# Three projections take h by the norm's weight, and the mean's factor multiplies their sums

## What was changed

For gate and up in both layers and for the second layer's first projection, the split input is h times the norm's weight, without the factor 1/root(mean). GpSimd adds the squares of h, one matmul by ones sums them behind slab 2 of chunk 0, and the factor (`late`) is ready for chunk 0's sums. Each chunk's sum is multiplied by it on VectorE. For this purpose the first trip of the loops is written out. For the projection, VectorE also builds the normed input in the arena, and x_parts is replaced by it, quarter by quarter, behind the last slabs that read it; the woven products that follow read the normed input. In every lead behind a `Post`, the split of slab 1 moves ahead of the root, and the last quarter's scaling behind it. The core of the diff:

```diff
 # Linear.ahead
+        peeled = 0
+        if self.folded is not None:
+            peeled = 1
+            for g in range(BODY):
+                step(g, None)
+                if g == 1:
+                    self.folded.factor(eng, part)
+                elif part == "low" and self.folded.x is not None and 2 <= g < 6:
+                    self.folded.normed_input(eng, g - 2)
...
+            if self.folded is not None and self.folded.x is not None:
+                self.folded.replace(eng, part, self, g)
 # Linear.dve_epilogue, plain (the projection)
+                nc.vector.tensor_tensor(tmp, ps, tmp, ALU.add).then_inc(core.unscaled.sem, 1)
+                dve.wait_ge(core.unscaled.sem, core.unscaled.base + q + 1 + trip)
+                nc.vector.tensor_tensor(dst, tmp, bcast(self.folded.late, n), ALU.mult).then_inc(free.sem, 1)
 # the other kinds (gate and up)
-        nc.vector.tensor_tensor(tmp, ps, tmp, ALU.add).then_inc(core.summed.sem, 1)
+            nc.vector.tensor_tensor(tmp, ps, tmp, ALU.add).then_inc(core.unscaled.sem, 1)
+            dve.wait_ge(core.unscaled.sem, core.unscaled.base + q + 1 + trip)
+            nc.vector.tensor_tensor(tmp, tmp, bcast(self.folded.late, n), ALU.mult).then_inc(core.summed.sem, 1)
 # Linear.run, TensorE
+                        if self.folded is not None and i is None and g == 2:
+                            self.folded.late_sum(pe)
...
+                if self.folded is not None:
+                    chunk(0, None)
+                    pe.wait_ge(*lead.root.at(lead.first() + 1))
+                    for q in range(1, self.body):
+                        chunk(q, None)
 # Lead
+    def late_sum(self, pe):
+        pe.wait_ge(*self.squares_summed.at(1))
+        m.nc.tensor.matmul(m.ps[:, 7, 0:T], m.const("ones"), self.squared(0)[:, 0, :], start=True, stop=True).then_inc(*self.sums.up())
+    def pool(self, pool):
+        acc = self.squared(0)
+        for q in range(1, 4):
+            pool.wait_ge(*self.squares.at(n + q + 1))
+            done(pool, tt(acc, acc, self.squared(q), ALU.add), m.pool_step)
+        done(pool, tt(acc[:, 0:2, :], acc[:, 0:2, :], acc[:, 2:4, :], ALU.add), m.pool_step)
+        tt(acc[:, 0, :], acc[:, 0, :], acc[:, 1, :], ALU.add).then_inc(*self.squares_summed.up())
+    def factor(self, eng, part):
+        if part == "high":
+            eng.wait_ge(*self.sums.at(n + 1))
+            root_mean(m, m.ps[:, 7, 0:T], self.late, D).then_inc(*self.root.up())
+        else:
+            eng.wait_ge(*self.root.at(n + 1))
+            done(eng, m.nc.vector.reciprocal(self.late, self.late), m.dve_step)
+    def normed_input(self, dve, q):
+        for k in range(4 * q, 4 * q + 4):
+            ins = self.m.nc.vector.scalar_tensor_tensor(self.x[:, k, :], self.m.h[:, k, :], self.weight[:, k:k + 1], self.late,
+                                                        ALU.mult, ALU.mult)
+    def replace(self, eng, part, stream, g):
+        s = g - stream.n_slabs + 4
+        for q in {1: (0, 1), 2: (2,), 3: (3,)}.get(s, ()):
+            at = QUARTERS[q]
+            if part == "high":
+                stream.used(eng, stream.n_slabs - 4 + q)
+                eng.wait_ge(*self.normed.at(q + 1))
+                m.nc.scalar.activation(m.x_hi[:, at, :], self.x[:, at, :], ACT.Copy).then_inc(*self.high.up())
+            else:
+                eng.wait_ge(*self.high.at(4 + q + 1))
+                m.nc.vector.tensor_tensor(m.x_lo[:, at, :], self.x[:, at, :], m.x_hi[:, at, :].bitcast(F32), ALU.subtract)
 # Lead.act
+            if stream is not None:
+                stream.high(act, 1)
             post.scale(act, 2)
-            post.scale(act, 3, 1)
             act.wait_ge(*self.sums.at(1))
             root_mean(m, m.ps[:, 0, 0:T], self.inv[:, 0, :], D).then_inc(*self.root.up())
-            if stream is not None:
-                stream.high(act, 1)
+            post.scale(act, 3, 1)
...
+        if self.late is not None:
+            for q in range(4):
+                act.wait_ge(*self.added.at(q + 1))
+                scale(q)                  # writes x_hi: h times weight
+                square(q)
+            return
 # Lead.dve: x_lo = h * weight - x_hi, one quarter behind the additions to h
+        def weighted_low(q):
+            dve.wait_ge(*self.high.at(q + 1))
+            for k in range(4 * q, 4 * q + 4):
+                ins = nc.vector.scalar_tensor_tensor(m.x_lo[:, k, :], m.h[:, k, :], self.weight[:, k:k + 1],
+                                                     m.x_hi[:, k, :].bitcast(F32), ALU.mult, ALU.subtract)
+            ins.then_inc(*self.ready.up())
```

More of the change, by code:

```diff
@@ L82, in __init__ @@
         self.factor_ready = self.sig("factor_ready")
-        self.cross_copied, self.summed = self.sig("cross_copied"), self.sig("parts_summed")
+        self.cross_copied, self.summed, self.unscaled = self.sig("cross_copied"), self.sig("parts_summed"), self.sig("parts_unscaled")
         self.tmp = self.sb("tmp", [P, 2, CW // P, T])
@@ L292, in step @@
                     self.post.fold(eng)
-        if self.ahead_trips > 0:
-            with eng.Fori(0, self.ahead_trips) as i:
+        peeled = 0
[7 more added lines that the diff above has]
+                    self.folded.normed_input(eng, g - 2)
+        if self.ahead_trips > peeled:
+            with eng.Fori(peeled, self.ahead_trips) as i:
                 for g in range(BODY):
                     step(g, i)
-        for g in range(max(self.ahead_trips, 0) * BODY, self.n_slabs):
+        for g in range(max(self.ahead_trips, peeled) * BODY, self.n_slabs):
             step(g, None)
+            if self.folded is not None and self.folded.x is not None:
+                self.folded.replace(eng, part, self, g)
     def where(self, q, i):
@@ L345, in dve_epilogue @@
         if self.plain():
-            nc.vector.tensor_tensor(dst, ps, tmp, ALU.add).then_inc(free.sem, 1)
-            return
-        nc.vector.tensor_tensor(tmp, ps, tmp, ALU.add).then_inc(core.summed.sem, 1)
+            if self.folded is None:
+                nc.vector.tensor_tensor(dst, ps, tmp, ALU.add).then_inc(free.sem, 1)
+            else:
+                nc.vector.tensor_tensor(tmp, ps, tmp, ALU.add).then_inc(core.unscaled.sem, 1)
+                dve.wait_ge(core.unscaled.sem, core.unscaled.base + q + 1 + trip)
+                nc.vector.tensor_tensor(dst, tmp, bcast(self.folded.late, n), ALU.mult).then_inc(free.sem, 1)
+            return
+        if self.folded is None:
+            nc.vector.tensor_tensor(tmp, ps, tmp, ALU.add).then_inc(core.summed.sem, 1)
+        else:
+            nc.vector.tensor_tensor(tmp, ps, tmp, ALU.add).then_inc(core.unscaled.sem, 1)
+            dve.wait_ge(core.unscaled.sem, core.unscaled.base + q + 1 + trip)
+            nc.vector.tensor_tensor(tmp, tmp, bcast(self.folded.late, n), ALU.mult).then_inc(core.summed.sem, 1)
         if self.kind == "mul":
@@ L366, in run @@
         self.post = post
+        self.folded = lead if isinstance(lead, Lead) and lead.late is not None else None
         self.begin(after)
@@ L405, in chunk @@
                         mm.then_inc(core.slab_used, 1)
+                        if self.folded is not None and i is None and g == 2:
+                            self.folded.late_sum(pe)
                 if lead is not None:
                     lead.pe(pe)
-                if trips:
-                    with pe.Fori(0, trips) as i:
+                if self.folded is not None:
[3 more added lines that the diff above has]
+                        chunk(q, None)
+                peeled = 0 if self.folded is None else 1
+                if trips > peeled:
+                    with pe.Fori(peeled, trips) as i:
                         for q in range(self.body):
@@ L438, in run @@
             core.summed.base += self.total
+        if self.folded is not None:
+            core.unscaled.base += self.total
         if self.kind == "mul":
@@ L1023, with __init__ @@
 class Lead:
-    def __init__(self, m, post, weight, x, shift=None, landed=None, ada=None):
+    def __init__(self, m, post, weight, x, shift=None, landed=None, ada=None, late=None):
         self.m, self.post, self.weight, self.x, self.shift, self.landed, self.ada = m, post, weight, x, shift, landed, ada
+        self.late, self.squares_summed = late, m.sig("squares_summed")
         self.inv = m.tmp[:, 1, 0:2, :]
@@ L1065, in pe @@
             return
+        if self.late is not None:
+            if self.ada is not None:
+                ada_part(1)
+            return
         for q in range(4):
@@ L1071, in pe @@
             ada_part(1)
+    def late_sum(self, pe):
+        m = self.m
+        pe.wait_ge(*self.squares_summed.at(1))
+        m.nc.tensor.matmul(m.ps[:, 7, 0:T], m.const("ones"), self.squared(0)[:, 0, :], start=True, stop=True).then_inc(*self.sums.up())
+    def pool(self, pool):
+        m, n, tt = self.m, self.first(), self.m.nc.gpsimd.tensor_tensor
+        acc = self.squared(0)
```

(57 more changed lines are left out.)

## The program it belongs to

```python
def rms_norm(x, w):
    xf = x.astype(jnp.float32)
    y = xf * lax.rsqrt(jnp.mean(xf * xf, axis=-1, keepdims=True) + NORM_EPS)
    ...                                   # times w

for l in range(2):
    u = rms_norm(h, norm_pre_mix[l])
    p = u @ w_in[l]                       # split by columns into the four groups
    ...
    h = h + rms_norm(mixed, norm_post_mix[l])
    u = rms_norm(h, norm_pre_ffn[l])
    ffn = (silu(u @ w_ffn_gate[l]) * (u @ w_ffn_up[l])) @ w_ffn_down[l]
    h = h + rms_norm(ffn, norm_post_ffn[l])
```

## The kernel as it stood

| | value |
|---|---|
| median of three runs | 4196.0 us |
| profiled execution, own time | 4190.33 us |
| its span | 4188.5 us |
| TensorE (PE) busy | 3723.1 us, 89% |
| VectorE (DVE) busy | 2038.7 us, 49% |
| ScalarE (ACT) busy | 1763.3 us, 42% |
| GpSimd (POOL) busy | 1663.8 us, 40% |
| granted TensorE clock, mean | 0.945 |

### Profiler output for the unedited kernel

The page is one execution under the profiler, slowest core; times in us unless marked ns, Lnnn a source line. Parts: engine busy times, 40 slices in busy tenths (PEclk is TensorE's granted clock), DMA queues, the critical chain, the costliest instruction groups (busy, mean ns, idle before and its releaser), DMA issues. The chain is left out here.

```text
span 4188.5 us, 60600 instructions
## 1 busy us (share of the span) xinstructions
PE 3723.1 (89%) x25774; PEld 3305.2 (79%) x25774; DVE 2038.7 (49%) x1984; ACT 1763.3 (42%) x1711; POOL 1663.8 (40%) x663
## 2 busy tenths in 40 slices
PE   7788888799999998787888799999998889979988
PEld 6787787688888887676878688888887788878777
DVE  4545532555555555544533555554555433244454
ACT  4415333544443444415343544444445324544433
POOL 0425555399990000324556299993000124540000
PEclk9999999899999999998989899999999979999999
DMA  5413334477774554413334477775554623335543
GB/s 169 140 52 107 113 116 142 153 231 238 235 238 171 181 190 131 141 52 96 106 118 131 138 238 234 240 235 176 191 181 159 201 63 106 121 103 186 165 151 121
DMA packets 380589, 655.51 MB, mean 157 GB/s; under 512 B 14912, under 2 KB 191952, under 8 KB 379504
## 3 DMA queue, kind: packets, MB, share of 16 engines
q1 hardware_dynamic: 365488, 598.24, 43.7%
q0 software_dynamic: 14912, 54.53, 3.8%
HBM read 645.37 MB, written 6.29 MB: 156 GB/s over the span
## 5 line engine op out<-in xcount | busy, mean ns | idle before, releaser
L213 PE MATMUL ps<-x_parts,w_hi 128*128 128x512 f32 x6160 | 2195.5, 401 | 120.7 <-ACTq L419 43.1
L184 ACT ACTIVATE w_hi<-weight_ring 128x2048 fp32r<-128x2048 f32 (+1 forms) x564 | 1065.8, 1890 | 1627.2 <-PE ps L214 1085.9
L214 PE MATMUL ps<-x_parts,w_lo 128*128 128x256 f32 x6160 | 1734.7, 282 | 0.0
L213 PEld LDWEIGHTS ps<-x_parts,w_hi 128*128 128x128 f32 x6160 | 1171.2, 190 | 418.9 <-issue 53.0
L192 DVE TENSOR_TENSOR w_lo<-weight_ring,w_hi 128x2048 fp32r<-128x2048 f32 x392 | 959.7, 2448 | 1073.7 <-ACT w_hi L184 1073.7
L192 POOL TENSOR_TENSOR w_lo<-weight_ring,w_hi 128x2048 fp32r<-128x2048 f32 (+1 forms) x172 | 792.5, 4611 | 1432.0 <-ACT w_hi L184 1431.9
L214 PEld LDWEIGHTS ps<-x_parts,w_lo 128*128 128x128 f32 x6160 | 1177.0, 191 | 0.0
L538 PE MATMUL ps<-x_parts,w_hi 128*128 128x256 f32 x2592 | 791.0, 305 | 138.7 <-POOL w_lo L192 76.2
L539 PE MATMUL ps<-x_parts,w_hi 128*128 128x256 f32 x2592 | 754.6, 291 | 0.0
L540 PE MATMUL ps<-x_parts,w_lo 128*128 128x256 f32 x2592 | 753.3, 291 | 0.0
L538 PEld LDWEIGHTS ps<-x_parts,w_hi 128*128 128x128 f32 x2592 | 519.5, 200 | 173.5 <-POOL w_lo L192 94.8
(11 more groups left out here) (389 smaller groups left out, 2639.5 us busy)
## 6 DMA issues: line engine op xcount, KB each, us to landing
weight_ring<-in_w_in SPq DMA_DIRECT2D x212, 1024.0 KB, 5.2
weight_ring<-in_w_ffn_gate SPq DMA_DIRECT2D x88, 1024.0 KB, 5.3
weight_ring<-in_w_ffn_up SPq DMA_DIRECT2D x88, 1024.0 KB, 5.3
weight_ring<-in_w_ffn_down SPq DMA_DIRECT2D x88, 1024.0 KB, 5.2
spare<-in_w_ada POOLq DMA_DIRECT2D x96, 512.0 KB, 4.4
weight_ring<-in_w_out SPq DMA_DIRECT2D x32, 768.0 KB, 4.8
weight_ring<-in_w_out SPq DMA_DIRECT2D x24, 1024.0 KB, 5.1
weight_ring<-in_w_br_a SPq DMA_DIRECT2D x8, 1024.0 KB, 5.1
```

What stands on the lines that cost most here:

```text
L184: core.nc.scalar.activation(core.w_hi[:, g % 2, at], core.ring[:, (self.start + g) % RING, at], ACT.Copy)\
L213: mm(out, hi, core.x_parts[:, x, :, :].rearrange("p a t -> p (a t)"), start=first, stop=False)
L214: return mm(out[:, 0:T], lo, core.x_hi[:, x, :], start=False, stop=last)
```

## Forecast, written ahead of the run

The prediction took TensorE to bound the kernel where the change acts. Its terms, -38 + 26 + 3 + 3 + 2.5 = about -3 us, less one for a colder TensorE, gave 4194 us, range 4178 to 4210.

## Timing with the edit

The kernel now needs 0.6% more time.

The changed kernel took 4217.34 us (median of six runs) beside 4192.84 us for the kernel before in the same comparison: ratio 1.006, 95% interval 1.0046 to 1.0074, about 25 us slower. The profiled execution took 4214.91 us, its span is 4213.1 us against 4188.5.

A forecast was written before the change was run, and what follows sets the result against it.

The forecast's parts named there:

- a colder clock: TensorE at the leads' earlier starts: a colder clock takes one us off the gain.
- The leads: Gate/up twice and one projection: products start about 12.8 us earlier in each of three leads, some 38 us gained.
- The first step of this term: Start of gate/up: the low part needs only the weighted quarter, so it can start at 796.2, about 12.8 us earlier.
- The loops of gate and up: Gate chunks pay 1.2 us a trip, 11 trips, two layers, 26 us; odd chunks overrun slightly, 3 us together.
- a late gate chain: Gate chunk, sum to silu to next weight split: already 0.5 us late, so the multiply reaches TensorE nearly whole.
- The ends: Last chunk's multiply delays the down projection by 1.4 us twice; replacing the last quarter after the projection costs about 2.5 us.
- the replaced input: Behind the second layer's first projection: replacing the last quarter costs about 2.5 us.
- The way to a slower end: About 4208 us if trips pay 1.45 us or more and colder first slabs return 2 to 3 us per lead; slower 0.26.

## Looking back

### Why the prediction was wrong

The forecast was 4194 us, no change from 4196, in a range of 4178 to 4210. The time was 4217, above that range and 1.006 times that of the kernel before. The terms of the forecast, which come to -2.5 us with one us for a colder clock, stand here beside the profiled executions.

**The leads: forecast -38 us, measured -12.** This is the step that failed: "Later quarters follow within a slab's time, and the late sum and root hide behind chunk 0." The first step of this term held: products began at 795.8 us where 796.2 was forecast. But from the first root to the copy of chunk 0's sums, the three leads became only 4.2, 3.6 and 4.5 us shorter. While GpSimd adds squares, VectorE's weighted splits of the input stand still: four operations took 1.67 us with GpSimd idle, 5.99 beside two of its additions. The third slab's weight split came late, TensorE stood 5.26 us, and the mean granted clock was 0.66 in that stretch of 10 us. That wait, another of 0.78 us for the second quarter, and about 2.2 us for seven pairs of products that then took 0.64 us each in place of 0.35 come to 8.2 us in this lead. With GpSimd's additions left out and all else as changed, this lead became 8.5 us shorter than in the changed kernel. The three leads were then 12.7, 10.1 and 12.8 us shorter than before the change, 35.6 together and near the forecast of 38, and the kernel took 0.9984 of the time before. The additions were priced as something off the critical path; they are off it, but they hold up an engine that is on it.

The Trainium skill (SBUF — State Buffer, "SBUF: two separate sides") says that a VectorE instruction with two SBUF inputs and a GpSimd instruction that reads SBUF take one shared port pair by an exclusive lock, whole instruction by whole instruction. By that rule the trace agrees: single splits of 0.48 us lasted 2.62 and 2.66 us, each until just after a GpSimd addition ended, and at most 0.49 us with the additions left out.

**The loops of gate and up: forecast +29 us, measured +31.** Right in sum by luck, wrong in its parts: a cost that was forecast too low and a gain that was not forecast nearly cancel. In the gate chunks, the even ones, the multiply lengthens the chain from the gate sum over silu to the next weight split, as forecast: without the gate multiply the kernel took about 28 us less than the changed one. The multiply of the up chunks, the odd ones, was forecast at 3 us in the loops and 3 at their ends, and leaving it out gave about 17. With GpSimd's additions already gone, leaving out both multiplies took the ratio from 0.9984 to 0.9865, 50 us, and the two loops from 990.6 to 950.7 us. So the multiplies cost 40 to 50 us. What covered that was a gain which the forecast had not seen. In the loop before, ScalarE loads a function table twice a trip, 1.28 us each, and the load at the loop's head delays the high part of a weight slab that TensorE waits for, as in these rows of the kernel before:

```profile
862.94 1.28 ACT L184 ACT_TABLE_LOAD   x1 [2.79 <-PE ps L214]
864.23 1.92 ACT L184 ACTIVATE w_hi<-weight_ring 128x2048 fp32r<-128x2048 f32 x1
...
869.41 0.50 PE L213 MATMUL ps<-x_parts,w_hi 128*128 128x512 f32 x1 [1.03 <-DVE w_lo L192]
```

Eight of the 15 waits that the forecast took as support for a late gate chain, 5.9 of their 9.9 us, stand here at the head, and seven, 4.0 us, behind a silu. Behind the written-out first trip both loads are gone; that part alone, put into the kernel before, made it 26 us faster (ratio 0.9938), the two loops 20.6 us shorter. The two effects do not add. Where the table load stays, both multiplies put into the kernel before cost 26 us (ratio 1.0061) and lengthen the two loops by 32.6 us; where it is gone, in the kernels without GpSimd's additions, they cost 50 us and lengthen the loops by 39.9. (The times are known to about 10 us each.) A row with the load shows VectorE done with the up chunk's operations 0.2 us after the high part that the load had delayed; in a row without it the high part is there 1.5 us before VectorE is free, and TensorE waits 1.49 us. So in these rows the up multiply hides behind the load, and takes its place on the chain where the load is gone. How much of the difference this explains is argued, not shown: no run has the up multiply alone with the load in place.

**The ends: forecast +5.5, measured +7.** The down projection's first product came 1.26 us later behind the loop, twice (1.4 was forecast). Chunks 1 to 3 of the projection took 1.0 us more, and the woven products behind it started 5.33 us after its last copy instead of 1.64: 3.7 us for the replaced input, forecast 2.5.

The measured terms give -12.3 + 31.0 + 2.5 + 1.0 + 3.7 = +26 us; the spans differ by 24.6, the medians by 24.5. The colder clock at the earlier starts, forecast at 1 us, was not seen by itself: with the additions left out, the leads keep nearly the whole gain.

The way to a slower end that the prediction named, 4208 us by every trip paying 1.45 us and cold first slabs, had the right sign and the wrong cause: the loops paid in sum what the middle of the forecast said, and the leads lost their gain to GpSimd.

**The main cause of the outcome:** the multiplies by the late factor in gate and up cost 40 to 50 us on chains that TensorE already waited for, and the leads, which were to pay for them, returned 12 us in place of 38, because GpSimd's sum of squares stops VectorE just where the leads need it. The written-out first trip paid about 20 us back, by the loops' lengths.

What stays open: the loops with GpSimd's additions left out were 8.6 us shorter together than in the changed kernel, and one layer's loop differs from the other's by up to 6 us in some executions. No run tells how much of it is spread. The stretch from the third layer's first root to the last root of the kernel, with the same code each time, took 1000.0, 1011.3 and 1001.3 us in the kernel before and the two kernels made from it, and 994.3 to 1006.7 us in the changed kernel and the four made from it.

### What to carry to other kernels

Before work is moved to GpSimd because it is off the path, look which VectorE instructions run beside it, and whether those are on the path; price them by a row where both engines run. Before an operation is added to a loop whose consumer already waits now and then, take its whole length as the cost for each trip, and check whether an unrelated delay, such as a table load, hides one copy of it: a hidden cost comes back when the delay goes. A loop that uses two function tables is worth a look at its head: writing out one trip was the cheapest gain here, and it needed nothing else of the change.

### What the runs showed of the hardware

A ScalarE table load of 1.28 us stood twice in each trip of a loop that alternates copies and silu; with the first trip written out, which ends with silu's table in place, the loop had none. The Trainium skill (ScalarE activation tables: per-element evaluation and per-set limits, "Table sets in the compiler and the runtime") says that table loads are placed block by block; the rows of the loop before agree, with nine loads at the loop's head and nine at silu in 440 us. With the trip written out the loop had none, so what stood ahead of the loop counted too.

VectorE's weight splits of 128x2048 took 2.29 us beside an idle GpSimd, and anything from 2.28 to 3.41 us (mean 2.62) in the changed kernel's first loop, where GpSimd ran its small products. The longest, 3.41 us, began 0.03 us after a GpSimd instruction of 128x512 that lasted 1.30 us. An input split of 128x256 beside one GpSimd addition of 3.31 us took 2.62 us in place of 0.48. In these two cases the loss, 1.1 and 2.1 us, stays below the length of the neighbour's instruction, whatever the length of one's own.
